# FFN blocks of the hidden tiles: the first two pairs are summed and split at other places of the order

## What was changed

The four sums of the first pair of inner tiles (j = 0) get a buffer of their own: the first in `c22`, three in `ff_first_sums`, which lies on tiles 18 to 20 of `ff_blocks_a`. GpSimd makes them ahead of the last `x_sums`; ScalarE and VectorE split all blocks of that pair in the plain units (before: the copy-only block in cycle 0, the rest in cycle 1). The sums of the second pair (j = 2) are made on GpSimd inside cycle 0 (before: at the end of cycle 1), and its blocks are split around and in cycle 0, the low parts of the last ones in cycle 1 (before: cycles 1 and 2). In cycle 1 VectorE now takes `second_sum` (which writes `c22`) right after `low(old, 3)`. The arithmetic is the same and so is the number of operations.

```diff
@@ -241,6 +241,18 @@
     snap_z = sb("ff_snap_z", [TH], where=xh_at + 22 * TH * 4)
     snap_u = sb("ff_snap_u", [2, TH], where=xh_at + 23 * TH * 4)
     hsum = sb("ff_hidden_sums", [4, TH], where=xh_at + 25 * TH * 4)
+    first_sums = [c22, sb("ff_first_sums", [3, TH], where=low_at + 18 * TH * 4)]
+
+    def hidden_sum_of(j, b):
+        if j == 0:
+            return first_sums[0][:, :] if b == 0 else first_sums[1][:, b - 1, :]
+        return hsum[:, b, :]
+
+    def hidden_sums_of(j, at):
+        if j > 0:
+            return hsum[:, at, :]
+        return first_sums[0][:, :].unsqueeze(1) if at.start == 0 else first_sums[1][:, at.start - 1:at.stop - 1, :]
+
     hblocks = [[lows[:, 0:7, :], lows[:, 14:21, :], highs[:, 7:14, :]],
                [lows[:, 7:14, :], highs[:, 0:7, :], highs[:, 14:21, :]]]
 
@@ -1363,12 +1375,12 @@
 
                 k, b, src, sums, _, made = block_piece(j, what)
                 if j == 0:
-                    act.wait_ge(S("xt_low"), 2 * KP * (f + 1))
+                    act.wait_ge(S("xt_low"), 2 * KP * f + 6)
                 if j >= PART:
                     product_done(act, [w for w in units if w.kind == "out" and w.part == j // PART - 1][-1], 3)
                 if sums:
                     act.wait_ge(S("hsum"), 4 * (9 * f + j // 2) + sums)
-                    src = hsum[:, src, :]
+                    src = hidden_sums_of(j, src)
                 else:
                     tile_gated(j + (what == "b2"))
                     src = hb[:, j // 2 % 2, src, :]
@@ -1407,6 +1419,8 @@
             x_lift(3, 1)
             split(n + 7, u + 6)
             high(w, 1)
+            for what in ("b1", "t1", "b2", "t234"):
+                blocks_high(0, what)
             head_silu(3)
             for c in range(N_UNITS + 1):
                 new, old, older, ahead = stage(units, c)
@@ -1418,6 +1432,9 @@
                 if closes(older):
                     for j, _, _ in steps:
                         blocks_high(j, "b2")
+                if c == 0:
+                    act.wait_ge(S("unit"), count("unit", u + HEAD))
+                    blocks_high(2, "b1")
                 if new and new.kind == "in":
                     snapshot(new, snap_a[:, :], 1, "out2", new.v)
                 if old and old.kind == "in":
@@ -1438,9 +1455,6 @@
                     snapshot(new, snap_z[:, :], 5, "out7", new.v)
                 if new:
                     lift(new, 7)
-                if c in (1, 2):
-                    for what in ("t1", "b2", "t234"):
-                        blocks_high(2 * c - 2, what)
                 if not closes(older):
                     for j, first, second in steps if c > 1 else ():
                         if first:
@@ -1464,8 +1478,9 @@
                     silu(old, 0)
                 if ahead:
                     lift(ahead, 6)
-                if c <= 1:
-                    blocks_high(2 * c, "b1")
+                if c == 0:
+                    for what in ("t1", "b2", "t234"):
+                        blocks_high(2, what)
                 if closes(old) and old.j < 3 * PART:
                     blocks_high(old.j - 1, "t2")
             plain_high(NTILE - 1)
@@ -2036,7 +2051,7 @@
 
                 k, b, src, sums, done, made = block_piece(j, what)
                 dve.wait_ge(S("hb_high"), 5 * (9 * f + j // 2) + done)
-                src = hsum[:, src, :] if sums else hb[:, j // 2 % 2, src, :]
+                src = hidden_sums_of(j, src) if sums else hb[:, j // 2 % 2, src, :]
                 nc.vector.tensor_tensor(hblocks[1][k][:, b, :], src, hblocks[0][k][:, b, :], ALU.subtract)\
                     .then_inc(S("hb_low"), made)
 
@@ -2105,9 +2120,13 @@
             head_scaled(fa, 6)
             low(w, 1)
             low(w, 5)
+            for what in ("b1", "t1", "b2"):
+                blocks_low(0, what)
             head_scaled(fb, 7)
             head_gated(3)
             low(w, 6)
+            blocks_low(0, "t234")
+            blocks_low(2, "b1")
             for c in range(N_UNITS + 1):
                 new, old, older, ahead = stage(units, c)
                 steps = pairs_at(units, c)
@@ -2117,6 +2136,8 @@
                     if c > 2:
                         first_sum(old)
                     low(old, 3)
+                    if c == 1:
+                        second_sum(old)
                 if older and older.kind == "in" and not closes(older):
                     gated_a(older)
                 if old and closes(older):
@@ -2128,16 +2149,15 @@
                 if closes(older):
                     for j, _, _ in steps:
                         blocks_low(j, "b2")
-                if old and not closes(older):
+                if old and not closes(older) and c > 1:
                     second_sum(old)
+                if c == 1:
+                    blocks_low(2, "t234")
                 if closes(older):
                     for j, _, _ in steps:
                         blocks_low(j, "t34")
                 if c == N_UNITS:
                     split(n + (HEAD + 2 * N_UNITS))
-                if c == 2:
-                    for what in ("t1", "b2", "t234"):
-                        blocks_low(2, what)
                 if not closes(older) and c > 1:
                     for j, first, second in steps:
                         if first:
@@ -2178,8 +2198,6 @@
                     continue
                 if c <= 1:
                     if old:
-                        for what in ("t1", "b2", "t234"):
-                            blocks_low(0, what)
                         last_of_sums(old)
                     low(ahead, 5)
                     if old:
@@ -2187,7 +2205,9 @@
                     first_sum(new)
                     low(new, 4)
                     low(ahead, 6)
-                    blocks_low(2 * c, "b1")
+                    if c == 0:
+                        for what in ("t1", "b2"):
+                            blocks_low(2, what)
                     continue
                 if not closes(older):
                     for j, first, second in steps:
@@ -2710,11 +2730,12 @@
             def hidden_sums(j):
 
                 src = [hb[:, j // 2 % 2, b, :] for b in range(4)]
-                dst = [hsum[:, b, :] for b in range(4)]
+                dst = [hidden_sum_of(j, b) for b in range(4)]
                 done = 4 * (9 * f + j // 2)
+                if j == 2:
+                    pool.wait_ge(S("unit"), u + HEAD)
                 if j == 0:
-                    pool.wait_ge(S("unit"), u + HEAD)
-                past(pool, "hb_low", 5 * (9 * f + j // 2))
+                    past(pool, "hb_low", 5 * (9 * f + j // 2))
                 pool.wait_ge(S("head_gated"), HEAD // 2 * f + j + 2)
                 nc.gpsimd.tensor_tensor(dst[0], src[0], src[1], ALU.subtract).then_inc(S("hsum"), 1)
                 pool.wait_ge(S("hsum"), done + 1)
@@ -2725,6 +2746,8 @@
 
             w = units[0]
             for k in range(KP):
+                if k == KP - 1:
+                    hidden_sums(0)
                 x_sums(k)
             weight_sum(w, 1)
             high(w, 5)
@@ -2740,6 +2763,8 @@
                     high(new, 7)
                 if ahead:
                     weight_sum(ahead, 1)
+                    if c == 0:
+                        hidden_sums(2)
                     high(ahead, 5)
                 if new and not closes(old):
                     high(new, 4)
@@ -2750,9 +2775,6 @@
                     high(new, 4)
                 if ahead:
                     weight_sum(ahead, 3)
-                if c <= 1:
-                    hidden_sums(2 * c)
-
         def load_tables(h):
             pool.dma_start(ctab[:, :], d["ctab"][h]).then_inc(S("ctab_in"), 16)
 
```

## The computation

```python
def swiglu(x, w_in, w_out):
    a, b = jnp.split(x @ w_in, 2, axis=-1)
    return (jax.nn.silu(a) * b) @ w_out
...
for i in range(DEPTH):
    x = x + 0.5 * swiglu(rmsnorm(x, norm_ffn1[i]), ffn1_w_in[i], ffn1_w_out[i])
    ... # mixer: HGRN2 and GLA heads in layer 0, retention in layer 1
    x = x + 0.5 * swiglu(rmsnorm(x, norm_ffn2[i]), ffn2_w_in[i], ffn2_w_out[i])
    gate = jax.nn.sigmoid(rmsnorm(x, norm_ple[i]) @ ple_w_gate[i])
    x = x + gate * (p[i] @ ple_w_proj[i])
```

## The kernel as it stood

| | before |
|---|---|
| time, median of three executions | 2772.42 us (2763.5, 2772.42, 2774.34) |
| span of the profiled execution (one execution; its own time is not told apart from the three above) | 2770.1 us |
| TensorE matmul busy | 2668.3 us (96%) |
| TensorE weight load busy (overlaps) | 2539.5 us (92%) |
| VectorE busy | 1773.8 us (64%) |
| ScalarE busy | 1337.0 us (48%) |
| GpSimd busy | 1379.1 us (50%) |
| DMA, mean rate | 92 GB/s |

### One profiled run, no edit

The page is one execution under the profiler, slowest core; times in us unless marked ns, Lnnn a source line. Parts: engine busy times, 40 slices in busy tenths (PEclk is TensorE's granted clock), DMA queues, the critical chain, the costliest instruction groups (busy, mean ns, idle before and its releaser), DMA issues. The chain is left out here.

```text
span 2770.1 us, 51628 instructions
## 1 busy us (share of the span) xinstructions
PE 2668.3 (96%) x19134; PEld 2539.5 (92%) x19134; DVE 1773.8 (64%) x2803; ACT 1337.0 (48%) x2376; POOL 1379.1 (50%) x1493
## 2 busy tenths in 40 slices
PE   8999999999999999999899999999999999999997
PEld 7899999988889999999899999797888799899996
DVE  6778865654546787757778865352535256787865
ACT  6565554332246566555555653222222236566553
POOL 3777743442325777723677754030302124777732
PEclk9999999999999999999999999999999999999998
DMA  3233322121122323232233234242323322223321
GB/s 131 78 92 103 92 91 82 63 79 47 47 68 71 91 88 99 82 108 77 65 104 93 85 107 153 91 151 80 131 99 134 114 100 79 82 85 106 92 96 55
DMA packets 109049, 255.78 MB, mean 92 GB/s; under 512 B 12496, under 2 KB 37216, under 8 KB 108800
## 3 DMA queue, kind: packets, MB, share of 16 engines
q1 hardware_dynamic: 96192, 206.73, 24.1%
q0 software_dynamic: 12608, 45.75, 4.5%
HBM read 227.65 MB, written 24.77 MB: 91 GB/s over the span
## 5 line engine op out<-in xcount | busy, mean ns | idle before, releaser
L1966 DVE TENSOR_TENSOR wl<-ps,wh 128x512 fp32r<-128x512 f32 (+1 forms) x480 | 303.4, 633 | 162.3 <-POOL wh L2684 87.8
L1724 DVE TENSOR_TENSOR wl<-raw,wh 128x1024 fp32r<-128x1024 f32 x168 | 226.4, 1348 | 214.4 <-ACT wh L1151 209.2
L1023 PE MATMUL ps<-ff_x_high,wh 128*128 128x288 f32 x1152 | 341.2, 296 | 4.7 <-DVE wl L1966 2.5
L1151 ACT ACTIVATE wh<-raw 128x1024 fp32r<-128x1024 f32 x169 | 178.6, 1057 | 340.8 <-PE ps L596 171.6
L1023 PE MATMUL ps<-ff_x_low,wh 128*128 128x288 f32 x1152 | 341.2, 296 | 0.0
L1023 PE MATMUL ps<-ff_x_high,wl 128*128 128x288 f32 x1152 | 340.4, 295 | 0.0
L1327 ACT ACTIVATE ps<-ff_w_sums 128x512 f32<-128x512 f32 (+1 forms) x352 | 191.0, 552 | 257.4 <-POOL ff_w_sums L2708 256.8
L596 PE MATMUL ps<-xh,wh 128*128 128x288 f32 x1248 | 299.1, 321 | 15.1 <-DVE wl L1724 11.1
L596 PE MATMUL ps<-xh,wl 128*128 128x288 f32 x1248 | 271.0, 299 | 0.0
L596 PE MATMUL ps<-xl,wh 128*128 128x288 f32 x1248 | 269.7, 298 | 0.0
L1966 DVE TENSOR_TENSOR ff_more_low<-ps,ff_more_high 128x512 fp32r<-128x512 f32 (+1 forms) x348 | 219.1, 629 | 69.2 <-POOL ff_more_high L2684 50.9
(11 more groups left out here) (378 smaller groups left out, 7363.3 us busy)
## 6 DMA issues: line engine op xcount, KB each, us to landing
raw<-in_w SPq DMA_DIRECT2D x169, 512.0 KB, 3.5
raw<-in_w SPq DMA_DIRECT2D x288, 256.0 KB, 2.7
raw<-in_w SPq DMA_DIRECT2D x192, 192.0 KB, 2.4
rS<-in_s_ret POOLq DMA_DIRECT2D x28, 512.0 KB, 6.8
out_ret_s<-rS POOLq DMA_DIRECT2D x28, 512.0 KB, 3.8
x<-in_xT SPq DMA_DIRECT2D x8, 288.0 KB, 5.7
out_yT<-x SPq DMA_DIRECT2D x8, 288.0 KB, 2.5
S<-in_s_hgrn POOLq DMA_DIRECT2D x4, 512.0 KB, 3.8
```

The costliest lines, as they stand in the source:

```text
L1023: last = nc.tensor.matmul(bank(w, q), lhsT=slot(w, q, wt)[:, t], rhs=rhs, start=(k == 0 and (wt, r) == (0, 0) and q in (1, 5, 2)), stop=(k ...
L1151: nc.scalar.activation(wh[:, n.mod(2), :], raw[:, r, :], ACT.Copy).then_inc(S("hi_made"), 1)
L1724: nc.vector.tensor_tensor(wl[:, n.mod(2), :], raw[:, n.mod(NRAW), :], wh[:, n.mod(2), :], ALU.subtract)\
L1966: nc.vector.tensor_tensor(slot(w, q, 1)[:, c], src[:, c], slot(w, q, 0)[:, c], ALU.subtract)\
```

## A guess before measuring

The prediction took TensorE to bound the kernel: 2772.4 us, less 27.3 us of waits, plus 4 us of new waits, gives 2749 us, rounded. It put the time between 2741 and 2763 us 8 times in 10.

## Timing with the edit

Faster: a run takes 1.1% less time than it did.

| | before | after |
|---|---|---|
| time, median | 2772.10 us (4 executions, 2763.5 to 2774.34) | 2738.15 us (4 executions, 2735.27 to 2741.01) |
| ratio to before | | 0.9885, 95% interval 0.9866 to 0.9904 |
| the same comparison again | 2769.58 us (7 executions) | 2739.24 us (4 executions), ratio 0.9893, interval 0.9874 to 0.9911 |
| profiled execution: its time, its span | span 2770.1 us | 2735.27 us, span 2733.4 us |
| TensorE matmul busy | 2668.3 us | 2652.7 us |

The change made the kernel 1.1% faster, by 34.0 us in the first comparison and 30.3 us in the second, from median to median. The ratios are not quotients of the medians; by them the gain is 31.9 and 29.6 us. The predicted 2749 us was too high, and the measured time lies just under the range.

The account below looks back on a forecast made before the run.

Parts of the forecast that it names:

- GpSimd's sums of the second pair: Moved into cycle 0 of each FFN: some 3.3 us of GpSimd's work falls into 5.98 us of its idle time.
- the three kinds of wait at the head of the FFNs: TensorE's waits for product 4's read (22.6 us), a low weight part (2.5) and ff_c's sum (2.2): nearly gone.
- GpSimd's sums and VectorE's own splits: Cycle 2: VectorE stands 3.68 us for GpSimd's weight copy, waits 1.33 us for ScalarE and splits until 101.4 us.
- VectorE's three splits: First pair, plain units: some 2.7 us go into 3.01 us before the last plain unit ends, a tight fit.
- The two splits behind them: Behind the first pair's three splits: some 2.2 us, standing before the low part that product 2 of cycle 0 needs.
- The new waits: Allowance for waits the moved work brings: 1 us for each FFN, 4 us in all.
- nothing of the gain is given back behind cycle 2: Behind cycle 2 VectorE soon stood idle again, so the gain should not be given back; no size given.
- the change can win only what TensorE stands idle: Start of the four FFNs: the gain is limited to TensorE's idle time there, 27.3 us, about 6.8 us per FFN.

## Review

### Why the prediction was right on the cause and too small on the gain

The main cause: in cycle 2 of each FFN, TensorE stood idle for 5.0 us until VectorE had read product 4, because VectorE was held up by GpSimd's sums of the second pair and by the splits of that pair. These were 20.0 of the 27.3 us of waits that went, and TensorE ran at 1.2 GHz behind each of the four, which cost about 7.2 us more. The change takes both causes out of the way. With the second pair alone put back the wait was 4.6 us again in each FFN and the kernel took 2763.35 us against 2766.88 us before, ratio 0.9986; the whole change has 0.9885 and, in a second comparison, 0.9893.

- **Which waits go.** The prediction took the three kinds of wait at the head of the FFNs, 27.3 us, as nearly gone. They went whole: the trace after has none of them. Right.
- **What held VectorE up.** The prediction named two things, GpSimd's sums and VectorE's own splits. The splits count by themselves: with only them put back the wait was 2.2 us. The sums add 2.4 us on top, since with sums and splits put back it was 4.6 us. What the sums do without the splits was not measured.
- **Whether the moved work finds room.** VectorE's three splits were put at 2.7 us into 3.01 us of idle time ahead of the last plain unit's end. They took 2.6 us, and 0.49 us of idle time was left there, which was right. The two splits behind them, put at 2.2 us, took 2.6 us, and no wait of TensorE came of it. GpSimd's sums of the second pair were put at 3.3 us into 5.98 us of idle time, which was wrong: they could begin only after 3.25 us of idle time, took 4.5 us, and pushed GpSimd's next weight copy back by 3.2 us. That this cost TensorE nothing was luck, as the prediction hadn't asked when their input is ready.
- **The new waits.** They were allowed 1 us in each FFN, 4 us in all, and measured 6.2 us. The prediction expected them from the moved splits. One is 1.56 us in place of 0.20 us in the plain units of the first FFN, since VectorE's and GpSimd's operations, now side by side, lengthened one another (two operations of VectorE together from 1.55 to 2.39 us, two sums of GpSimd from 0.81 to 1.34 and 1.33 us). The other is a wait of up to 0.8 us in the first out-units, which TensorE now reaches while VectorE still has work: 3.3 us in all. They were hidden behind the long wait before: with the second pair put back, and the wait with it, that row was 5.7 us again, as in the kernel before. So the forecast that nothing of the gain is given back behind cycle 2 was wrong by these 3.3 us.
- **The step that failed.** The prediction said that "the change can win only what TensorE stands idle". The waits of 5 us cost more than their length here: the granted clock fell to 1.2 GHz in or right after each, and 65 matmuls behind the four waits took 15.5 us instead of 8.3 us. That term, about 7.2 us, was missing from the sum and from the range. With it the sum is 2772.1 - 27.3 - 7.2 + 6.2 = 2743.8 us; 2738.15 and 2739.24 us were measured. A pause of TensorE put into cycle 10 of the changed kernel, 7.2 us on average, brought the same half clock there, and the kernel took 2778.87 us, 11 us more than pauses alone make (2739.24 + 28.7 = 2767.9 us, from another chip, on which the kernel before took 2.7 us more). The 85 slow matmuls behind its four pauses account for 9.7 of these.
- **What is open.** 2 to 6 us of the measured gain have no row of their own. The profiled executions also differ in the clock of the mixer (mean 0.94 before, 0.97 and 0.95 after, over 400 us), in code that didn't change. The same kernel before had mean clocks from 0.982 to 0.988 over 22 executions, so chance of this size occurs, but the runs don't tell whether all of it is chance. Two executions with the same mean clock of 0.987, one of each kernel, were 23.2 us apart. That VectorE and GpSimd hold one another up is argued from rows that overlap; no run moved one of the two alone.

### What to carry to other kernels

When TensorE is busy for 96% of the time, list its few long waits and look at the granted clock just behind each: a wait of 5 us here cost 6.8 us. Find in such a wait everything that its last releaser did before it, since here one engine's work left 2.2 us of the wait and both engines' work had to go to remove it. Before work is moved into idle time, ask when its input is ready: GpSimd's sums could use only the end of theirs. Work that is moved beside work of the other of VectorE and GpSimd is to be priced at more than its lone duration (two operations of VectorE together took 2.39 us here instead of 1.55 us).

### What the runs showed of the hardware that was not expected

- A single wait of TensorE of 5.0 us, in a stream that was otherwise busy, was followed by 1.2 GHz in all four FFNs of the kernel before, for 2.7 to 4.7 us of work. After waits of 2.2 us it happened in three FFNs of four.
- The four 5.0 us waits are alike, but the half clock behind them lasted 4.7, 3.7, 4.4 and 2.7 us of work. From one execution of the kernel before to the next the whole time goes with the clock too: three with a mean clock of 0.988 took 2762.11 to 2762.85 us, and one with 0.984 took 2770.91 us.
- VectorE's split of the 128x288 sum in ff_c took 0.45 us in one FFN and 1.56 us in the other three. In the first FFN, where it took 1.56 us, a weight sum of GpSimd (1.39 us, from 66.62 us) ran beside it. In the third, where it took 0.45 us, that sum began only after it had ended.
